# Five transposes of the second layer by DMA instead of TensorE, and the bias rows in bf16 by SyncE

## The edit

In the second layer (`c.r >= 8`, meta chunks left out, and for `PT` the first block of a sequence left out) each turning is a transposing DMA issued by SyncE, from SBUF to SBUF, at positions of its own. Consumers wait for the DMA's semaphore in place of the PSUM copy's. `yag` and `yrg` read SBUF. The rotating `k` buffers are 11 instead of 15, the semaphores for weight tiles 12 instead of 16, and a buffer `kt4` is new. The bias rows are kept and stored in bf16, and SyncE loads them.

```diff
+TURN = {"nT": 8, "PT": 8, "yaT": 8, "yrT": 8, "rkT": 8}
+DMA_OF = {"nT": "hD", "PT": "pD", "yaT": "aD", "yrT": "rD", "rkT": "kD"}
+def turn_of(kind, c, a):
+    if c.meta or c.r < TURN[kind] or (kind == "PT" and c.k == 0 and a[0] == 0):
+        return kind
+    return DMA_OF[kind]
...
+       'hD': 0.3, 'pD': 2.8, 'pDPV': 7.5, 'aD': 0.8, 'aDg': 2.6,
+       'kD': 0.2, 'kDr': 1.8, 'rD': 0.6, 'rDg': 2.6}
...
-                p += LAG["PT"]
-                put(p, "PT", c, (b, g))
-                put(p + .1, "pte", c, (b, g))
-                p += LAG["PV"]
+                if turn_of("PT", c, (b, g)) == "pD":
+                    put(p + LAG["pD"], "pD", c, (b, g))
+                    p += LAG["pDPV"]
+                else:
+                    p += LAG["PT"]
+                    put(p, "PT", c, (b, g))
+                    put(p + .1, "pte", c, (b, g))
+                    p += LAG["PV"]
                 put(p, "PV", c, (b, g))
...
-N_WSEM = 16
+N_WSEM = 12
+N_TURN = 3
...
-    G_h = nc.dram_tensor("Gscr", [8, 384], F32)
+    G_h = nc.dram_tensor("Gscr", [8, 384], BF16)
...
-    NF, NK, NX = 11, 15, 5
+    NF, NK, NX = 11, 11, 5
...
-                    pe.wait_ge(*at("hTe", c, c.nb - 1))
+                    for b in range(c.nb):
+                        pe.wait_ge(*turned("nT", c, b, "hTe"))
...
-                    pe.wait_ge(*at("pte", c, a))
+                    pe.wait_ge(*turned("PT", c, a, "pte"))
...
-                elif kind == "bld":                                  # GpSimd
-                    pl.wait_ge(d_L, 16)
-                    e.dma_start(out=brev, in_=bass.AP(G_h, 0, [[1, 128], [384, 8], [1, 256]])).then_inc(d_bias, 16)
...
+                elif kind == "bld":                                  # SyncE
+                    sp.wait_ge(d_L, 16)
+                    e.dma_start(out=brev, in_=bass.AP(G_h, 0, [[1, 128], [384, 8], [1, 256]])).then_inc(d_bias, 16)
...
+            def turn(kind, c, a, out, src):                          # SyncE
+                d, n = landed((kind, c.i, a))
+                if n > 16:
+                    sp.wait_ge(d, n - 16)
+                e.dma_start_transpose(out=out, in_=src).then_inc(d, 16)
...
+                elif kind == "hD":
+                    sp.wait_ge(*at("nmul", c, a))
+                    if c.r >= 2:
+                        sp.wait_ge(*at("pj", reals[c.r - 2], ("m", (7, G_ORDER[2]))))
+                    turn(kind, c, a, hT_of(c)[:, :, a * 128:(a + 1) * 128], hh[:, :])
+                elif kind == "pD":
+                    sp.wait_ge(*at("ex", c, a))
+                    sp.wait_ge(*gone(s))
+                    turn(kind, c, a, pT[s[0]][:, :, :], pp[p_of.of[("ex", c.i, a, 0)][0]].rearrange("p a b -> p (a b)"))
+                elif kind == "aD":
+                    sp.wait_ge(*at("yae", c, (a, 1)))
+                    sp.wait_ge(*gone(s))
+                    turn(kind, c, a, kb[s[0]][:, :].rearrange("p (a b) -> p a b", a=4), ...)
+                elif kind == "rD":
+                    sp.wait_ge(*at("rfin", c, a))
+                    sp.wait_ge(*gone(s))
+                    turn(kind, c, a, kb[s[0]][:, :].rearrange("p (a b) -> p a b", a=4), ...)
+                elif kind == "kD":
+                    n = NB - last_state(c, reals, NB - 1)
+                    sp.wait_ge(*at("rtB", c, ("rk", a)))
+                    if c.r >= 2 and turn_of("rkT", reals[c.r - 1], 0) == "kD":
+                        q = reals[c.r - 1]
+                        sp.wait_ge(*at("kv", q, NB - 1 - last_state(q, reals, NB - 1)))
+                    turn(kind, c, a, kt4[:, 0:n, a * 128:(a + 1) * 128], big["krT"][:, a, 0:n * 128])
```

More of the change, by code:

```diff
@@ L210 @@
        'out0': 0.36,
-       'out1': 0.42}
+       'out1': 0.42,
+       'hD': 0.3,
+       'pD': 2.8,
+       'pDPV': 7.5,
+       'aD': 0.8,
+       'aDg': 2.6,
+       'kD': 0.2,
+       'kDr': 1.8,
+       'rD': 0.6,
+       'rDg': 2.6}
+TURN = {"nT": 8, "PT": 8, "yaT": 8, "yrT": 8, "rkT": 8}
[4 more added lines that the diff above has]
+    return DMA_OF[kind]
 RSQRT = 8
@@ L291, in norm @@
             put(q + b * step - LAG["nmul"], "nmul", c, b)
-            put(q + b * step, "nT", c, b)
-            put(q + b * step + .1, "hTe", c, b)
+            if turn_of("nT", c, b) == "hD":
+                put(q + b * step + LAG["hD"], "hD", c, b)
+            else:
+                put(q + b * step, "nT", c, b)
+                put(q + b * step + .1, "hTe", c, b)
     def project(p, nm, t, c):
@@ L313, in project @@
                 put(p + (0.15 if c.i < 2 else LAG["rtB"]), "rtB", c, (nm, t))
+                if nm == "rk" and turn_of("rkT", c, t) == "kD":
+                    put(p + LAG["kD"], "kD", c, t)
             elif nm in ("ag", "rg", "cg"):
@@ L428, in make_order @@
                 if g == 1:
-                    q = max(p + LAG["yaT"], at[("ag", 3)] + 2.0) + .01 * b
-                    put(q, "yaT", c, b)
-                    put(q + .1, "yag", c, b)
+                    if turn_of("yaT", c, b) == "aD":
+                        put(p + LAG["aD"], "aD", c, b)
+                        put(max(p + LAG["aD"] + LAG["aDg"], at[("ag", 3)] + 2.0) + .01 * b, "yag", c, b)
+                    else:
+                        q = max(p + LAG["yaT"], at[("ag", 3)] + 2.0) + .01 * b
+                        put(q, "yaT", c, b)
+                        put(q + .1, "yag", c, b)
         for c in lead + [cur]:
@@ L437, in make_order @@
                     p = k0 + (KV_AT if i else FIRST["kv"])[b] - (1.0 if c.meta else 0.0)
-                    put(p, "rkT", c, b)
-                    put(p + LAG["kte"], "kte", c, b)
+                    if turn_of("rkT", c, b) == "rkT":
+                        put(p, "rkT", c, b)
+                        put(p + LAG["kte"], "kte", c, b)
                     p += LAG["kv"]
@@ L460, in make_order @@
                     put(q, "rfin", c, b)
-                    put(q + LAG["yrT"], "yrT", c, b)
-                    put(q + LAG["yrT"] + .1, "yrg", c, b)
+                    if turn_of("yrT", c, b) == "rD":
+                        put(q + LAG["rD"], "rD", c, b)
+                        put(q + LAG["rD"] + LAG["rDg"], "yrg", c, b)
+                    else:
+                        put(q + LAG["yrT"], "yrT", c, b)
+                        put(q + LAG["yrT"] + .1, "yrg", c, b)
         for t in range(4):
@@ L649, in build_program @@
         "kte": lambda c, a: [ends(c, "kv", a)],
+        "aD": lambda c, a: [ends(c, "yag", a)],
+        "rD": lambda c, a: [ends(c, "yrg", a)],
         "rme": lambda c, a: [ends(c, "rO", a)],
-        "rfin": lambda c, a: [ends(c, "yrT", a)],
-        "yae": lambda c, a: [ends(c, "yaT", a[0])] if a[1] == 0 else [],
+        "rfin": lambda c, a: [ends(c, turn_of("yrT", c, a), a)],
+        "yae": lambda c, a: [ends(c, turn_of("yaT", c, a[0]), a[0])] if a[1] == 0 else [],
     })
     km_of = Slots(order, place, 6, {"tme": lambda c, a: [ends(c, "mixe", a)] if c.meta else []})
-    p_of = Slots(order, place, 3, {"ex": lambda c, a: [ends(c, "PT", a)]})
-    pt_of = Slots(order, place, 3, {"pte": lambda c, a: [ends(c, "PV", a)]})
-    h_of = Slots(order, place, 2, {"nmul": lambda c, a: [ends(c, "nT", a)]})
+    p_of = Slots(order, place, 3, {"ex": lambda c, a: [ends(c, turn_of("PT", c, a), a)]})
+    pt_of = Slots(order, place, 3, {"pte": lambda c, a: [ends(c, "PV", a)],
+                                         "pD": lambda c, a: [ends(c, "PV", a)]})
+    h_of = Slots(order, place, 2, {"nmul": lambda c, a: [ends(c, turn_of("nT", c, a), a)]})
     x_of = Slots(order, place, NX, {"xl": lambda c, a: [ends(c, "nmul", a)], "xrl": lambda c, a: [ends(c, "xst", a)]})
@@ L671, in build_program @@
         done = {k: sem("s_" + k) for k in kinds if k not in ("w", "ws", "bg", "xl", "xrl", "xst", "rtl", "gpl", "gql",
-                                                                  "once", "Lst", "bld")}
+                                                                  "once", "Lst", "bld", "hD", "pD", "aD", "rD", "kD")}
         done["se"] = sem("s_se")
@@ L684, in build_program @@
         d_conv = sem("d_conv")
+        d_turn = {k: [sem("d_%s%d" % (k, j)) for j in range(N_TURN)] for k in ("hD", "pD", "aD", "rD", "kD")}
         ps = [es.enter_context(nc.psum_tensor("ps%d" % k, [128, 512], F32)) for k in range(8)]
@@ L719, in build_program @@
         junk = sb([128, D], BF16, "junk")
+        kt4 = sb([128, NB, 512], BF16, "kt4")
         fb = [sb([128, 512], F32, "f%d" % k) for k in range(NF)]
@@ L726, in build_program @@
         Ybm = sb([128, 512], BF16, "Ybm")
-        Lr, rbT = gpost[0:8, 512:896], gpost[0:8, 896:928]
+        Lr, rbT = gpost[0:8, 512:704].bitcast(BF16), gpost[0:8, 896:928]
         nst = [sb([128, 24], F32, "nst%d" % k) for k in range(2)]
@@ L738, in build_program, with landed, turned @@
             "zq": lambda c, a: [ends(c, "zf", (min(a[0] + 1, c.nb - 1), 1))] if a[1] == 0 and a[0] % 2 == 0 else []})
+        def landed(key):
+            j = rank[key] - 1
```

(69 more changed lines are left out.)

## What the kernel has to compute

```python
h = rms_norm(x, g_pre)                        # turning 1: h to h^T for the projection
aq,ak,av,ag, rq,rk,rv,rg, cb,cc,cx,cg, merge = split(h @ w_in)       # 1024 x 8448
# A: window 128, 8 heads; bias = rel_bias[t5_causal_bucket(dist)], (128, 256, heads)
s = einsum('bnqhgd,bnkhd->bnhgqk', qb, kb) * 64**-0.5 + bias
p = exp(s - m) / (sum(exp(s - m)) + exp(sink - m))                   # turning 2: p to p^T
ya = einsum('bnhgqk,bnkhd->bnqhgd', p, vb) * silu(ag)                # turning 3: ya to ya^T
# B: retention in blocks of 128, 4 heads of 128
chunk_kv = einsum('bnjhd,bnjhe,hj->bnhde', kc, vc, zeta)             # turning 4: rk^T to rk
yr = group_norm(inner + cross) * silu(rg)                            # turning 5: yr to yr^T
yc = cb * conv3(cc * cx) * silu(cg)
mixed = sum(sigmoid(merge) * (branches @ w_branch)) @ w_out
x = x + rms_norm(mixed, g_post)
```

## Where the time went without the edit

| | |
|---|---|
| time, median of 3 (lowest to highest) | 2809.43 us (2809.03 to 2809.57) |
| profiled execution: span of its slowest core (the others) | 2814.4 us (2801.9 to 2807.2) |
| granted TensorE clock of that core, mean | 0.987 |
| busy share: TensorE, its weight load, VectorE, ScalarE, GpSimd | 96%, 48%, 68%, 42%, 32% |
| chain that ended last: TensorE / VectorE / DMA | 90% / 3% / 2% |
| 512 KB weight load by SyncE, issue to landing, median | 4.7 us |
| 512 KB weight load by GpSimd, first 110 us | 19.8 us |
| 512 KB load of `x` by SyncE, first 110 us | 12.6 us |
| bias rows `mx<-Gscr` by GpSimd, issued at 22.6 us | lands after 57.8 us |
| DMA engines' busy share from 0 to 100 us | 0.99 |

### Its profile

One profiled execution on the slowest core, in us unless ns is written; L12 is line 12 of the kernel. 1 busy time (PEld: TensorE's weight loads), 2 busy tenths in 40 slices (PEclk: granted clock), 3 DMA queues, 4 the chain that ended last, 5 costly groups with the idle time before them and its releaser, 6 DMA issues.

```text
span 2814.4 us, 56489 instructions; the slowest of 8 cores (2801.9 to 2814.4 us)
## 1 busy us (share of the span) xinstructions
PE 2694.5 (96%) x16712; PEld 1348.4 (48%) x17036; DVE 1903.6 (68%) x5043; ACT 1185.6 (42%) x2358; POOL 914.1 (32%) x821
## 2 busy tenths in 40 slices
PE   3799999999999999999999999999999999999996
PEld 2355545445454544544445454544545455454542
DVE  3676767578586766858578586766858577585753
ACT  2344535344353534435344353534435344443422
POOL 1003342433324333332433324332332433224243
PEclk8899999999999999999999999999999999999998
DMA  9969766766678766854545545554545545554352
GB/s 208 179 168 212 228 196 206 216 197 203 189 209 227 208 199 187 222 178 161 193 167 175 177 167 187 180 190 166 198 145 173 201 173 180 180 179 162 140 196 96
DMA packets 129729, 521.82 MB, mean 185 GB/s; under 512 B 15552, under 2 KB 16584, under 8 KB 122120
## 3 DMA queue, kind: packets, MB, share of 16 engines
q1 hardware_dynamic: 121240, 472.49, 50.0%
q0 software_dynamic: 8192, 45.68, 10.7%
HBM read 507.62 MB, written 78.72 MB: 208 GB/s over the span
## 4 chain that ended last, share of the span: by engine, by line
PE 90%; DVE 3%; issue 2%; DMA 2%; another core or an unknown queue 1%; POOL 1%; ACT 0%; SPq 0%; DVEq 0%; POOLq 0%; ACTq 0%
PE ps L888 57%; PE ps L1058 11%; PE ps L1071 8%; PE ps L913 4%; PE ps L948 2%; PE ps L932 1%; DMA w_bf<-wr 1%; PE ps L964 1%; PE ps L901 1%; PE ps L870 1%; PE ps L999 1%; PE ps L975 1%; PE ps L1027 1%; PE ps L986 0%
## 5 line engine op out<-in xcount | busy, mean ns | idle before, releaser
L888 PE MATMUL ps<-hT,wr 128*128 128x512 bf16 x7557 | 1754.5, 380 | 20.6 <-DVE ast L1445 2.4
L888 PEld LDWEIGHTS ps<-hT,wr 128*128 128x128 bf16 x7808 | 741.8, 98 | 843.2 <-issue 23.9
L1164 ACT ACTIVATE k<-ps 128x512 bf16<-128x512 f32 x384 | 228.8, 596 | 635.0 <-PE ps L888 633.3
L1739 POOL TENSOR_TENSOR x<-f,x 128x512 f32<-128x512 f32 (+1 forms) x130 | 183.1, 1423 | 595.4 <-DVE f L1613 595.3
L1587 DVE SCALAR_TENSOR_TENSOR f<-k,ps 128x512 f32<-128x512 bf16 x384 | 255.2, 684 | 162.5 <-PE ps L1058 159.2
L1719 POOL TENSOR_TENSOR f<-f 128x512 f32<-128x512 f32 (+1 forms) x136 | 165.0, 1214 | 503.5 <-DVE f L1587 503.0
L1445 DVE CUSTOM_DVE_ANT_0 f<-ps,bias,nsink 128x256 f32<-128x256 f32 (+2 forms) x520 | 214.6, 469 | 140.0 <-PE ps L932 133.4
L1176 ACT ACTIVATE p<-f,ast 128x256 bf16<-128x256 f32 (+2 forms) x520 | 216.3, 488 | 56.5 <-DVE ast L1445 56.5
L1071 PE MATMUL ps<-wr,mx 128*128 128x512 bf16 x1004 | 228.7, 381 | 4.7 <-POOL mx L1729 3.6
L1729 POOL TENSOR_TENSOR mx<-f 128x512 bf16<-128x512 f32 x128 | 171.8, 1342 | 79.7 <-DVE f L1587 69.4
L1151 ACT ACTIVATE f<-ps 128x512 f32<-128x512 f32 (+1 forms) x204 | 116.0, 571 | 144.8 <-PE ps L888 139.3
(11 more groups left out here) (174 smaller groups left out, 3201.8 us busy)
## 6 DMA issues: line engine op xcount, KB each, us to landing
wr<-w_bf SPq DMA_DIRECT2D x285, 512.0 KB, 4.7
wr<-w_bf SPq DMA_DIRECT2D x120, 768.0 KB, 5.1
wr<-w_bf SPq DMA_DIRECT2D x45, 1024.0 KB, 5.0
wr<-w_bf SPq DMA_DIRECT2D x120, 384.0 KB, 4.8
x<-x SPq DMA_DIRECT2D x64, 512.0 KB, 6.7
x<-xs SPq DMA_DIRECT2D x64, 512.0 KB, 6.5
xs<-x SPq DMA_DIRECT2D x32, 512.0 KB, 7.1
out<-x SPq DMA_DIRECT2D x32, 512.0 KB, 5.2
```

The source lines that it names most:

```text
L888: ins = e.matmul(ps[slot[0]][:, 0:c.W], lhsT=w[:, k, col:col + 128], rhs=x[:, k, 0:c.W], start=(k == 0), stop=(k == 7))
L1164: e.activation(out=k[:, 0:c.W], in_=ps[slot[0]][:, 0:c.W], func=AF.Tanh, scale=0.5).then_inc(done["tme"], 1)
L1739: e.tensor_tensor(out=x[0:r, hs], in0=z[0:r, :], in1=x[0:r, hs], op=ALU.add).then_inc(done["za"], 1)
```

## Measured

The edit saved 2.2% of the run time.

| | before | after |
|---|---|---|
| ratio of the times, 95% interval | | 0.9776 (0.9759 to 0.9794), 63 us shorter |
| profiled execution, span of the slowest core (all cores) | 2814.4 us | 2742.9 us (2732.4 to 2742.9) |
| matmuls of a core with a full record | 17036 | 15924 |
| busy share: TensorE, VectorE, ScalarE, GpSimd | 96%, 68%, 42%, 32% | 97%, 69%, 39%, 33% |
| the SyncE queue's packets, share of 16 engines | 121240, 50.0% | 270632, 61.6% |

The profiled execution after took 2744.4 us, another undisturbed one 2749.6 us; in the two others one half of the chip ran at a granted clock of 0.82, and they are left out of the ratio.

A forecast was written before the change was run, and what follows sets the result against it. The prediction took TensorE to bound the second layer and summed 2809 - 92 (transposing matmuls) - 18 (start) + 20 (new waits) = 2719 us, range 2685 to 2800 us.

The forecast's parts named there:

- TensorE bounds the second layer: Second layer: TensorE is busy 346.5 of 350 us, so work taken from it shortens the time almost one for one.
- What the turnings cost TensorE, 92 us: Second layer: the busy times of the five groups of transposing matmuls, about 92 us, leave TensorE.
- The start, 18 us: Start of the kernel: TensorE's 29.2 us wait for the bias rows goes, part returns as weight waits; gain 18 us.
- New waits for the DMAs, 20 us: Second layer: 20 us allowed for new TensorE waits, as the latency of transposing DMAs was unknown.
- Bandwidth holds: Second layer: 22 to 24 added DMAs per 170 us chunk, some 28 GB/s beside 177, should fit.
- The way to be slower: Second layer: transposes well over 9 us or delayed weight loads cost TensorE 200 us, about 2900 us; chance of slower 0.17.

## Afterwards

### Why the forecast held, and which of its terms were wrong

The change made the kernel 63 us faster (ratio 0.9776, 0.9759 to 0.9794). The main cause is that 1112 matmuls of 128 columns left TensorE's stream in the second layer, each worth about 56 ns, 62 us in all; with the turnings alone by DMA the kernel was 49 us faster. The bias rows alone gave another 14 us.

- **TensorE bounds the second layer, so work taken off it comes back almost one for one: right.** In a stretch of 1100 us TensorE was idle for 1.5 us before and for 6.4 us after, at full clock both times. With the turnings left out altogether, without DMAs in their place, 56.5 us of this layer's 1363.5 us went (core 1, from its first rv projection to its last matmul). 1072 of the removed matmuls lie in that stretch, 60 us. The last chunk is where the work taken away did not come back in full. 84 of the matmuls, 4.7 us, were gone from it, but from its first rv projection to the last matmul it took 195.1 us instead of 196.4 us on core 1 (196.8 us without any turning), and 2.0 us less than before in the mean of the cores. On core 1 TensorE waits there for the gated convolution of GpSimd 4.4 us instead of 2.6 us, and its granted clock is at 0.5 (1.2 GHz) around that wait for 6.8 us instead of 3.4 us (four of the eight cores stay at 3.4 us). Without any turning it was at 0.5 for 6.8 us twice.
- **What the turnings cost TensorE, 92 us: wrong by 30 us.** This is the step that failed. The term was the sum of the groups' busy times, about 82 ns a matmul. With every turning issued twice the kernel took only 61 us more for 1112 more matmuls, 55 ns each. A group of eight is drawn 0.62 us long, and the next matmul starts 0.46 us after the group's first: the end of a group's last matmul lies over its successor. 1112 times 56 ns are 62 us. The removed turnings stood in some 170 unbroken groups in the timeline, and 170 times 163 ns are another 28 us, which nobody waited for. The last 2 us are the 16 turnings of p that stay: they were put at 1.3 us of busy time but are drawn 227 ns each (2.5 us for 11), 3.6 us. The Trainium skill's "TensorE: Matmul & The Clock Gate", section "Wait — 56ns, not 53.3ns?", has a start-to-start of 55.6 ns for 128 columns at 2.4 GHz; the runs agree (55 and 56 ns, at granted clock 1.00). The Trainium skill's "Perfetto Trace Analysis", section "Identifying the Most-Contended Engine", warns against matmul busy time as a measure of how close TensorE is to its roofline, because matmuls are pipelined; reading it as a cost made a third of a term here that was not there. The page says that pipelined instructions look smaller in a trace; here a group looked larger than it was, 0.62 against 0.46 us, and the measurement decides.
- **The start, 18 us: near, for a reason that was partly wrong.** With the bias part alone 14 us were gained (ratio 0.9951, 0.9934 to 0.9968). The forecast had the wait of 29 us for the bias rows vanish, because loads of SyncE landed in 13 us there, and 11 us of it return as waits for weights. In fact the rows took 37 us to land instead of 60, 12 to 17 us of the wait stayed (it was 26 to 31 us before), and of the 18 us that went on one core 14 us were kept.
- **New waits for the DMAs, 20 us: too many.** Against the kernel without any turning they cost 4 to 9 us, 7 us in the mean of the cores, from the first rv projection of the layer to that of its last chunk. Over the whole kernel the ratios differ by 11 us, with intervals that lie only just apart. A turning of p lands 5.2 us after its issue (median), where 8 to 9 us were planned for.
- **Bandwidth holds: right in the outcome, wrong in the size.** The DMAs move about 28 GB/s, as said, but take 22 points of the DMA engines' time for it, and weight loads of 512 KB land after 5.5 us, with the DMAs left out after 4.3 us. There was room for it.
- **The way to be slower (each turning of p well over 9 us, weight loads held up): did not happen.** TensorE's waits for the turned p are 0.5 to 4.0 us in all, and none for weights shows in the second layer.

The sum thus was -92 + 20 - 18 = -90 us, where the parts measured give -62 + 4 to 9 for waits + 3 for the last chunk - 14 = -64 to -69 us, and the two times -63 us. The turnings were put 30 us and the start 4 us too high, the 3 us of the last chunk were missed, and 11 to 16 us too much was allowed for waits: together 21 to 26 of the 28 us by which the time named was missed. That the waits were put too high hid part of the error in the turnings, which was luck. The range held because it was wide on the slow side.

### What to carry to other kernels

Price a group of small matmuls by the distance from its first start to the start of the matmul after it, not by its busy time: the drawn end of the last matmul overlaps what follows, and the shorter the groups, the more this adds (76 to 96 ns a matmul for groups of eight and four, where 56 were paid). If the timeline leaves doubt, issue the work twice and divide the difference. When an engine that is full gives work to the DMA engines, the price is latency in the schedule and share of the DMA engines; both were small here, with a DMA share of 0.53 before and consumers planned 8 us behind the issue. And look at the granted clock after each wait near the end, where a freed engine waits longer for the others: 1.8 us more of waiting came with 3.4 us more at half clock on four of the eight cores.

### What the hardware showed that was not expected

A transposing DMA took far more of the DMA engines than its bytes say. Core 1 from 1500 to 2600 us, its queues, and issues with KB each (the transposing ones have none) and median us from issue to landing:

```profile
q1 hardware_dynamic: 176706, 231.00, 74.2%
...
wr<-w_bf SPq DMA_DIRECT2D x131, 512.0 KB, 5.5
...
k<-k SPq DMA_TRANSPOSE x55, 3.8
pT<-p SPq DMA_TRANSPOSE x54, 5.2
...
kt<-krT SPq DMA_TRANSPOSE x28, 3.6
hT<-h SPq DMA_TRANSPOSE x24, 4.7
```

The same without any turning:

```profile
q1 hardware_dynamic: 50921, 200.57, 52.4%
...
wr<-w_bf SPq DMA_DIRECT2D x131, 512.0 KB, 4.3
```

The difference, 125785 packets and 30.4 MB in 21.8% of 1100 us, is 127 GB/s of engine time with packets of about 240 bytes; the rest of the queue's traffic runs at 200.57 MB in 52.4%, 348 GB/s. The Trainium skill's "Advanced Engine Details and Errata", section "X-Bar Transpose (TRN2)", calls transposing DMAs as fast as regular ones; these traces do not agree (127 against 348 GB/s of engine time), and they decide. Two reservations: part of the added share may be other loads slowed by sharing, and these are transposes from SBUF to SBUF of 128 or 256 KB only.

SyncE itself is held for 1.2 us by the issue of one such DMA (1225 ns, median of 60 turnings of p on core 1). With 22 to 24 of them in 160 us that is some 28 us of SyncE's time; whatever it costs is within the price of the DMAs above.

The product of yr with its gate runs on VectorE. With yr in PSUM it took 419 ns (median of 32, first layer); with the transposed copy in SBUF the median of 32 is 426 ns, but the mean is 784 ns, because 13 of them took 600 to 1495 ns. The same operation for ya stayed at 419 ns. Core 1 (duration in ns: lowest, median, highest), then one slow case in time (start, busy time):

```profile
L1648 DVE TENSOR_TENSOR srg<-ps,srg x32: 407/419/426, 170.7 to 1336.6; 128x512 bf16<-128x512 bf16 x32
L1648 DVE TENSOR_TENSOR srg<-k,srg x32: 410/426/1495, 1480.4 to 2618.8; 128x512 bf16<-128x512 bf16 x32
```

```profile
1485.86 2.99 POOL L1810 TENSOR_TENSOR x<-f,x 128x512 f32<-128x512 f32 x2 [27.90 <-DVE f L1685]
1486.50 1.23 DVE L1648 TENSOR_TENSOR srg<-k,srg 128x512 bf16<-128x512 bf16 x1 [0.18 <-DMA k<-k]
```

The trace shows what the slow ones share. On core 1, 15 of the 32 started while GpSimd was in such an addition (L1810); they took 477 to 1495 ns, and each ended 280 to 286 ns after that addition did. The 17 that started with GpSimd idle took 410 to 426 ns, and so did the products of ya, all of which started with GpSimd idle. With yr in PSUM, 45 of the 64 products before the change started while GpSimd was busy, and none took over 422 ns. So by this trace the operand moved from PSUM to SBUF is what made VectorE wait for GpSimd; no run tested it alone. VectorE is busy for 69% of the span and does not set the time.
